# Output projection as seven block products per group (one level of Strassen), with the Fourier gates multiplied as each class is finished

## The diff under test

Tokens of a group are split in two halves, the 1024 input channels into attention (512) and Fourier (512), and the output columns into two halves. Instead of eight block products the projection makes seven (`Y11, S3, S1, S2, Y12, S4, Y22`) of 4 channel blocks x 3 matmuls each. Four of their left operands are sums and differences of token halves, which GpSimd makes in every group (`sum3`, `sum1`, `sum2`, `sum4`); four of their right operands are sums of weight blocks, made once. The seven products go round the eight PSUM banks, and the outputs are put together in the residual rows: two sums (`u2_sum`, `u3_sum`) and five additions out of PSUM on VectorE, four additions of half rows on GpSimd. The attention operand has one buffer (`yin`, `gin`) instead of two, the rows have three buffers that serve for the load of the residual and for the store of the result. The Fourier gates are loaded whole into `y` ahead of the transform, and VectorE multiplies each finished bank by them in place, where ScalarE copied it before.

```diff
+HALF_K = KD // 2
+OPERANDS = 7
+Y11, Y_S3, Y_S1, Y_S2, Y12, Y_S4, Y22 = range(OPERANDS)
+SUMS0 = 3
+SUMS = 4
+READS = 7
+ADDS = 4
...
+def load_att(sp, k, g, att, sem):
 
     half = QB // 2
     blk, slot = divmod(g, 2)
     cols = slice(slot * half, (slot + 1) * half)
     att_v = k.att_dram.rearrange("(f e b) c q -> b e c f q", e=2, b=NQB)
+    for e in range(2):
+        sp.dma_start(att[e * HD:(e + 1) * HD], att_v[blk][e][:, :, cols]).then_inc(sem, 16)
...
+def load_scales(sp, k, g, inv, gate, sem):
+
+    half = QB // 2
+    blk, slot = divmod(g, 2)
+    cols = slice(slot * half, (slot + 1) * half)
     inv_v = k.inv_dram.rearrange("(f e b) q -> b e f q", e=2, b=NQB)
     for e in range(2):
-        rows = slice(e * HD, (e + 1) * HD)
-        sp.dma_start(att[rows], att_v[blk][e][:, :, cols]).then_inc(sem, 16)
-        sp.dma_start(inv[rows], inv_v[blk][e][:, cols].partition_broadcast(HD)).then_inc(sem, 16)
+        sp.dma_start(inv[e * HD:(e + 1) * HD], inv_v[blk][e][:, cols].partition_broadcast(HD)).then_inc(sem, 16)
...
+        W_OF = ("w11", "t3", "t1", "t2", "w21", "w22", "t4")
...
+        def bank(g, j):
+            return out_bank[(OPERANDS * g + j) % len(out_bank)]
...
+            def load_row(t):
+                if t >= 3:
+                    sp.wait_ge(s_row[t % 3], row_stored(t - 3))
+                sp.dma_start(rows[t % 3][:], x_v[t]).then_inc(s_row[t % 3], 16)
+
+            def store_row(t):
+                sp.wait_ge(s_out, t + 1)
+                sp.dma_start(out_v[t], rows[t % 3][:]).then_inc(s_row[t % 3], 16)
 
             sp.wait_ge(s_gacc, KD)
             sp.dma_start(k.final_bc[:], d["final_g"].partition_broadcast(P)).then_inc(s_final, 16)
             sp.wait_ge(s_z, 2 * SUBT)
-            sp.dma_start(w_o_raw[0][:], w_o_v[0]).then_inc(s_w[0], 16)
-            sp.wait_ge(s_z, Z_TILES)
-            load_group(0)
-            sp.dma_start(w_o_raw[1][:], w_o_v[1]).then_inc(s_w[1], 16)
+            for g in range(GROUPS):
+                sp.dma_start(y_flat[g], k.rest_dram[2 * AF + g]).then_inc(s_fg, 16)
+            load_att(sp, k, 0, yin[:], s_att_in)
+            sp.wait_ge(s_wg, 4)
+            load_scales(sp, k, 0, inv[0], gin, s_att_in)
             sp.wait_ge(s_dft, RADIX * GROUPS)
-            load_group(1)
-            for e in range(2):
-                sp.dma_start(x[e][:], x_v[e]).then_inc(s_x[e], 16)
-
+            for t in range(3):
+                load_row(t)
             for g in range(N_OG):
-                if g + 2 < N_OG:
-                    sp.wait_ge(s_ylo, g + 2)
-                    sp.wait_ge(s_yhi, g + 2)
-                    load_group(g + 2)
-                for e in range(2):
-                    t = g * 2 + e
-                    if g + 1 < N_OG:
-                        sp.wait_ge(s_add, t + 1)
-                        sp.dma_start(x[e][:], x_v[t + 2]).then_inc(s_x[e], 16)
-                    if t < TT - 1:
-                        sp.wait_ge(s_out, t + 1)
-                        sp.dma_start(out_v[t], res[e][:]).then_inc(s_ost[e], 16)
-            for n in range(2):
+                if g:
+                    store_row(2 * g - 2)
+                    load_row(2 * g + 1)
+                    store_row(2 * g - 1)
+                if g + 1 < N_OG:
+                    sp.wait_ge(s_gated, 2 * g + 2)
+                    load_scales(sp, k, g + 1, inv[1], gin, s_att_in)
+                if g and 2 * g + 2 < TT:
+                    load_row(2 * g + 2)
+                if g + 1 < N_OG:
+                    sp.wait_ge(s_sums, SUMS0 + SUMS * g + 3)
+                    sp.wait_ge(s_ylo, OPERANDS * g + 1)
+                    load_att(sp, k, g + 1, yin[:], s_att_in)
+            store_row(TT - 2)
+            for n, cols in enumerate((N1, N0)):
                 sp.wait_ge(s_out, TT + n)
-                sp.dma_start(out_v[TT - 1][:, HALVES[n]], res[1][:, HALVES[n]]).then_inc(s_ost[1], 16)
-            for e in range(2):
-                sp.wait_ge(s_ost[e], 16 * (N_OG + e))
+                sp.dma_start(out_v[TT - 1][:, cols], rows[(TT - 1) % 3][:, cols]).then_inc(s_row[(TT - 1) % 3], 16)
+            sp.wait_ge(s_row[(TT - 1) % 3], row_stored(TT - 1) + 16)
+            sp.wait_ge(s_row[(TT - 2) % 3], row_stored(TT - 2))
+            sp.wait_ge(s_row[(TT - 3) % 3], row_stored(TT - 3))
...
+            pool.wait_ge(s_wg, 2)
+            pool.wait_ge(s_dft, 2 * GROUPS)
+            pool.dma_start(tab[1][:], d["dft"][1]).then_inc(s_tab[1], 16)
+            nc.gpsimd.tensor_tensor(w_sum["t1"][:], w_sum["w12"][:], w_sum["w11"][:], ALU.subtract).then_inc(s_sums, 1)
+            pool.wait_ge(s_wg, 4)
+            pool.wait_ge(s_z, Z_TILES)
+            pool.wait_ge(s_sums, 1)
+            nc.gpsimd.tensor_tensor(w_sum["t2"][:], w_sum["w22"][:], w_sum["t1"][:], ALU.subtract).then_inc(s_sums, 1)
+            pool.wait_ge(s_wg, 5)
+            pool.wait_ge(s_sums, 2)
+            nc.gpsimd.tensor_tensor(w_sum["t4"][:], w_sum["w21"][:], w_sum["t2"][:], ALU.subtract).then_inc(s_sums, 1)
+
             for i in range(3):
                 pool.wait_ge(s_tab[i], 16)
-            pool.wait_ge(s_gzero, 2)
-            for t in range(TT):
-                e = t % 2
+
+            def sum3(h):
+                pool.wait_ge(s_gated, 2 * h + 2)
+                if h:
+                    pool.wait_ge(s_prod, slot_free(h, Y_S3))
+                else:
+                    pool.wait_ge(s_dft, 3 * GROUPS)
+                nc.gpsimd.tensor_tensor(y_raw[Y_S3][:], yin[:, :, T0], yin[:, :, T1], ALU.subtract).then_inc(s_sums, 1)
+
+            def sum1(h):
+                if h:
+                    pool.wait_ge(s_prod, slot_free(h, Y_S1))
+                else:
+                    pool.wait_ge(s_y, RADIX * GROUPS)
+                toks = slice(h * OG + P, (h + 1) * OG)
+                nc.gpsimd.tensor_tensor(y_raw[Y_S1][:, 0:2], y_tok[0][:, :, toks], yin[:, 0:2, T1], ALU.add)
+                nc.gpsimd.tensor_tensor(y_raw[Y_S1][:, 2:4], y_tok[1][:, :, toks], yin[:, 2:4, T1],
+                                        ALU.add).then_inc(s_sums, 1)
+
+            def sum2(h):
+                if h:
+                    pool.wait_ge(s_prod, slot_free(h, Y_S2))
+                pool.wait_ge(s_sums, SUMS0 + SUMS * h + 2)
+                nc.gpsimd.tensor_tensor(y_raw[Y_S2][:], y_raw[Y_S1][:], yin[:, :, T0], ALU.subtract).then_inc(s_sums, 1)
+
+            def sum4(h):
+                if h:
+                    pool.wait_ge(s_prod, slot_free(h, Y_S4))
+                pool.wait_ge(s_sums, SUMS0 + SUMS * h + 3)
+                toks = slice(h * OG, h * OG + P)
+                nc.gpsimd.tensor_tensor(y_raw[Y_S4][:, 0:2], y_tok[0][:, :, toks], y_raw[Y_S2][:, 0:2], ALU.subtract)
+                nc.gpsimd.tensor_tensor(y_raw[Y_S4][:, 2:4], y_tok[1][:, :, toks], y_raw[Y_S2][:, 2:4],
+                                        ALU.subtract).then_inc(s_sums, 1)
+
+            def root(t):
                 pool.wait_ge(s_mean, t + 1 if t < TT - 1 else TT + 1)
-                nc.gpsimd.tensor_tensor(rstd[e], mean[e], minus_half, ALU.pow).then_inc(s_rstd, 1)
+                nc.gpsimd.tensor_tensor(rstd[t % 2], mean[t % 2], minus_half, ALU.pow).then_inc(s_rstd, 1)
+
+            def add_p1(g):
+                t = 2 * g
+                pool.wait_ge(s_p1, g + 1)
+                pool.wait_ge(s_row[t % 3], row_loaded(t))
+                part = rows[t % 3][:, N0]
+                nc.gpsimd.tensor_tensor(part, part, p1[:], ALU.add).then_inc(s_add, 1)
+
+            def add_u(g):
+                pool.wait_ge(s_read, READS * g + 3)
+                part = rows[2 * g % 3][:, N1]
+                nc.gpsimd.tensor_tensor(part, part, u2_sum[:], ALU.add).then_inc(s_add, 1)
+                pool.wait_ge(s_read, READS * g + 4)
+                for cols in (N1, N0):
+                    part = rows[(2 * g + 1) % 3][:, cols]
+                    nc.gpsimd.tensor_tensor(part, part, u3_sum[:], ALU.add).then_inc(s_add, 1)
+
+            sum3(0)
+            sum1(0)
+            sum2(0)
+            sum4(0)
+            for g in range(N_OG):
+                if g:
+                    root(2 * g - 1)
+                add_p1(g)
+                if g == 0:
+                    add_u(g)
+                if g + 1 < N_OG:
+                    sum3(g + 1)
+                    sum1(g + 1)
+                    sum2(g + 1)
+                if g:
+                    add_u(g)
+                if g + 1 < N_OG:
+                    sum4(g + 1)
+                root(2 * g)
+            root(TT - 1)
...
+            def copy_p1(g):
+                act.wait_ge(s_prod, OPERANDS * g + 1)
+                if g:
+                    act.wait_ge(s_read, READS * (g - 1) + 4)
+                    act.wait_ge(s_add, ADDS * (g - 1) + 2)
+                nc.scalar.activation(p1[:], bank(g, Y11), ACT.Copy).then_inc(s_p1, 1)
+
+            def squares(t):
+                g, e = divmod(t, 2)
+                act.wait_ge(s_read, READS * g + 6 + e)
```

(258 more changed lines are left out.)

215 lines of the change are left out of this document (104 added, 111 removed).

## What the kernel has to compute

```python
def fourier_mix(u, w_f):
    b, n, _ = u.shape
    ug = u.reshape(b, n, N_FOURIER_GROUPS, FOURIER_GROUP_W).astype(jnp.float32)
    z = jnp.fft.fft2(ug, axes=(1, 3), norm='ortho').real.astype(u.dtype)
    y = jnp.einsum('bngc,gcd->bngd', z, w_f)
    return y.reshape(b, n, FOURIER_W)

def gated_merge(p, attn_out, w_f, w_o):
    ga = p[..., GA0:F0]
    fu = p[..., F0:GF0]
    gf = p[..., GF0:D_IN]
    y = jnp.concatenate([attn_out * jax.nn.silu(ga), fourier_mix(fu, w_f) * jax.nn.silu(gf)], axis=-1)
    return y @ w_o

def reference(x, c, ctx, c_ctx, norm_g, w_mod, b_mod, w_in, q_g, k_g, w_f, w_o, final_g):
    ...
        attn = blocked_gqa(q, jnp.concatenate([k, k_ctx], axis=1), jnp.concatenate([v, v_ctx], axis=1))
        x_new = x + gate[:, None] * gated_merge(p, attn, w_f[l], w_o[l])
    ...
    return rmsnorm(x, final_g)
```

## Where the time went without the edit

| what | before |
|---|---|
| median of the timed runs | 1393.73 us |
| the profiled execution | 1394.52 us |
| its span | 1392.7 us |
| TensorE busy, share of the span | 1355.6 us, 97% |
| VectorE busy | 869.0 us, 62% |
| ScalarE busy | 575.1 us, 41% |
| GpSimd busy | 616.8 us, 44% |
| the chain that ended last: share of TensorE | 87% |
| from 1240 to 1300 us: TensorE, VectorE, ScalarE, GpSimd busy | 60.00, 30.72, 12.54, 2.76 us |

### Its profile

One profiled execution on the slowest core, in us unless ns is written; L12 is line 12 of the kernel. 1 busy time (PEld: TensorE's weight loads), 2 busy tenths in 40 slices (PEclk: granted clock), 3 DMA queues, 4 the chain that ended last, 5 costly groups with the idle time before them and its releaser, 6 DMA issues.

```text
span 1392.7 us, 22322 instructions
## 1 busy us (share of the span) xinstructions
PE 1355.6 (97%) x7878; PEld 921.6 (66%) x7878; DVE 869.0 (62%) x1266; ACT 575.1 (41%) x1063; POOL 616.8 (44%) x309
## 2 busy tenths in 40 slices
PE   6898999999999999999999998999999999999998
PEld 4687885555555554555555454888887888778886
DVE  3597878877777787777778777412322721655452
ACT  3464425545545454554545456232222323522121
POOL 0342218988888899888888883000000000000000
PEclk9999999999999999999999999999999999999999
DMA  9676337110111111011111101922501051687752
GB/s 364 219 217 196 127 97 206 39 31 26 38 30 31 33 39 31 27 38 30 34 30 38 30 19 58 279 81 94 190 37 39 31 227 60 175 231 191 194 155 82
DMA packets 84486, 142.63 MB, mean 102 GB/s; under 512 B 7102, under 2 KB 54342, under 8 KB 83531
## 3 DMA queue, kind: packets, MB, share of 16 engines
q1 hardware_dynamic: 77034, 129.09, 30.3%
q0 software_dynamic: 6672, 12.58, 3.3%
q10 hardware_dynamic: 720, 0.15, 0.1%
HBM read 112.30 MB, written 29.50 MB: 102 GB/s over the span
## 4 chain that ended last, share of the span: by engine, by line
PE 87%; DVE 3%; issue 2%; DMA 2%; ACT 1%; SPq 0%; POOL 0%; DVEq 0%; POOLq 0%; ACTq 0%
PE pv_ps L1599 17%; PE ring_ps L1583 10%; PE ring_ps L1584 9%; PE acc L63 7%; PE acc L64 7%; PE acc L65 7%; PE ring_ps L1527 6%; PE o_ps L63 4%; PE o_ps L65 4%; PE o_ps L64 4%; PE q_ps L63 1%; PE q_ps L64 1%; PE q_ps L65 1%; DMA w_o_raw<-in_w_o 1%; PE kv_ps L63 1%
## 5 line engine op out<-in xcount | busy, mean ns | idle before, releaser
L1309 POOL TENSOR_TENSOR prob_sum<-prob_sum,prob 128x1024 f32<-128x1024 f32 x217 | 528.4, 2436 | 83.5 <-DVE prob_sum L1434 60.7
L1413 DVE TENSOR_REDUCE chunk_max<-ring_ps 128x1 f32<-128x512 f32 x496 | 307.7, 682 | 84.1 <-PE ring_ps L1527 83.0
L1348 ACT ACTIVATE prob<-ring_ps 128x512 f32<-128x512 f32 x576 | 290.1, 631 | 70.9 <-PE ring_ps L1584 70.6
L1599 PE MATMUL pv_ps<-prob,v 128*32 128x512 f32 x2304 | 260.7, 595 | 0.2 <-DVE att L1429 0.2
L1583 PE MATMUL ring_ps<-blk_q_hilo,k_hi 128*128 128x512 f32 x576 | 234.7, 407 | 2.6 <-ACT prob L1348 1.8
L1584 PE MATMUL ring_ps<-blk_q_negm,k_lo 68*128 68x512 f32 x576 | 227.5, 395 | 0.0
L1599 PEld LDWEIGHTS pv_ps<-prob,v 128*32 128x32 f32 x2304 | 68.2, 109 | 149.9 <-issue 134.0
L63 PE MATMUL acc<-hh,w_rest_hi 128*128 128x512 f32 x384 | 151.1, 394 | 1.8 <-DVE hl L98 1.8
L64 PE MATMUL acc<-hl,w_rest_hi 128*128 128x512 f32 x384 | 150.4, 392 | 0.0
L65 PE MATMUL acc<-hh,w_rest_lo 128*128 128x512 f32 x384 | 150.3, 391 | 0.0
L1583 PEld LDWEIGHTS ring_ps<-blk_q_hilo,k_hi 128*128 128x128 f32 x576 | 109.5, 190 | 51.7 <-DVE blk_q_negm L1195 13.8
(11 more groups left out here) (323 smaller groups left out, 1953.7 us busy)
## 6 DMA issues: line engine op xcount, KB each, us to landing
xt_raw<-in_xt SPq DMA_DIRECT2D x16, 512.0 KB, 5.8
x_tok<-in_x SPq DMA_DIRECT2D x16, 512.0 KB, 4.8
blk_q_max<-q_scratch SPq DMA_DIRECT2D x64, 128.0 KB, 2.6
blk_q_hilo<-q_scratch SPq DMA_DIRECT2D x32, 256.0 KB, 2.7
h_raw<-in_xg SPq DMA_DIRECT2D x4, 2048.0 KB, 9.4
rest_scratch<-stage SPq DMA_DIRECT2D x32, 256.0 KB, 2.3
gin<-rest_scratch SPq DMA_DIRECT2D x16, 512.0 KB, 11.0
x_res<-in_x SPq DMA_DIRECT2D x16, 512.0 KB, 5.1
```

Of the source, the lines that this page charges most:

```text
L1309: nc.gpsimd.tensor_tensor(acc_pool[slot][:], acc_pool[slot][:], prob[j][:], ALU.add).then_inc(s_psum, 1)
L1348: nc.scalar.activation(prob[j][:, e * QB:(e + 1) * QB], score_bank(t)[:], ACT.Exp).then_inc(s_exp, 1)
L1413: nc.vector.reduce_max(chunk_max[:, q, c:c + 1], ring[banks[c]][:], X_AXIS).then_inc(s_mfree, 1)
L1599: last = nc.tensor.matmul(pv_ps[row:row + QUAD], k.v[:, 2 * j + e, kvh, half * QUAD:(half + 1) * QUAD], prob[j][:, e * QB:(e + 1) * QB], s ...
```

## On the chip

Run time went up by 8.2%.

The change made the kernel slower: 1508.39 us (median of 4 runs, 1504.72 to 1511.06) against 1393.4 us for the kernel before, a ratio of 1.0817 with a 95% interval from 1.0795 to 1.0838. Slower was forecast, but 1408 us: the loss is 115 us and not 15.

A forecast was written before the change was run, and what follows sets the result against it. TensorE bounded the projection before; with the change a 26 us round of VectorE standing, gating and GpSimd additions would. Start 1208, about 25 for the first group, six rounds 156, about 19 for the last: 1408 us, range 1388 to 1425.

The forecast's parts named there:

- That TensorE's work shrinks by 22 us and does not pay: Output projection: 672 matmuls instead of 768, 19.4 us of TensorE per group instead of 22.2, but VectorE's round takes 26 us.
- That a circle through store and load would hold VectorE in each round: Output projection: attention load waits on row 2g-1's store and row 2g+2's load, so VectorE stands 8.5 us before gating.
- The work of a round: Projection round besides the standing: VectorE 5.0 us, gating 2.45, GpSimd's seven additions and the last operand about 10.
- About 25 through the first group: Projection's start: from 1208 us, about 25 us pass through the first group before the six rounds.
- The end: After the six rounds of the projection: about 19 us for the last group.
- The way to the other side: Projection: loads land much earlier, GpSimd keeps up, TensorE sets the pace, 1375 us; faster by over 0.5% had 0.14.

## Review

### Why the prediction was right in direction and wrong in size

The main cause of the 115 us lost is the order of SyncE's list. The attention operand's load for the next group was sent only after the finished rows had been stored, and behind 1 MB of scales, so VectorE stood 18.6 us in each of six rounds (111.9 us in all) before the gating product. With nothing changed but the place of those loads, ahead of the stores, the standing fell to 4.1 us in all and the kernel took 1406.47 us instead of 1508.39. That the operand has a single buffer, so that its load can't be sent a group earlier, is read from the program; no run tried a second one. The sums below go by the profiled execution, whose span of 1508.9 us lies 101 us above the forecast.

- **That TensorE's work shrinks by 22 us and does not pay** was right. The forecast was one matmul per 0.231 us, 84 instead of 96 per group, so 19.4 us a group. The round took 39.05 us, and TensorE waited for operands. Even with the loads moved the round was 22.1 us, no less than the 22.2 us of the kernel before: the matmuls saved were not on the path that sets the round.
- **That a circle through store and load would hold VectorE in each round** was right in its place and off in its size, and this is the step that failed: "with the issues I estimate 8.5 us in which VectorE stands" measured 18.6, which is 61 of the 101 us. The estimate does not follow from its own rows: 6.9 us is the median of an attention load and not its upper end ("up to 6.9"), and with 3.0 us for the store it makes 9.9 without any issue. And 6.9 was measured where the attention load was sent at the head of a burst; the gates at the end of that burst took 11.0. In the new list the attention load is at the end, and the 1 MB of scales that goes ahead of it is in no term of the sum. In one round the store took 4.4 us, the two attention loads were issued over 4.7 us instead of about 1.3, and the second landed 11.6 us after its issue, since two row loads and the scales had just been sent into the same queue. With the scales alone sent earlier the attention load landed in 4.8 us, the standing was 10.5 us, close to the estimate, and the kernel took 1457.24 us. With the wait for the landed store alone taken away it still took 1500.34. So the term was mis-sized mainly because the queue ahead was left out of it; the slower store is 1.4 of the 10 us.
- **The work of a round**, 17.4 us without the standing (5.0 up to the last scaling, 2.45 for the gating, about 10 for seven GpSimd additions and the last operand), measured 20.4. From the end of the gating to the last addition it was 12.5 us instead of 10: GpSimd's seven additions took 10.4 us and not 8.5 to 9. Instructions of VectorE and of GpSimd with two operands in SBUF took turns; so too the second scaling of a row took 2.3 us instead of 1.28 in each round. With the standing this makes the round 39.05 instead of 26 us, six times 13, or 78 of the 101 us.
- **"About 25 through the first group"** from 1208, a figure with no row behind it, measured 45.8 (to 1253.8 us): 21 of the 101. Of these, 8.8 are a later start, at 1216.9 us; the stretch before the projection was treated as free. VectorE's two gating products for the first group took 4.0 and 5.5 us instead of 1.22, as GpSimd formed sums of weights; the banks of the Fourier transform were read late, and TensorE stood 4.2 us at one of them. Without those sums on GpSimd the products took 1.22 us, and the kernel with the loads moved went from 1406.47 to 1400.24 us. The other 12 are the first group itself, 36.9 us from its first matmul to the last addition. With the loads moved it took 36.5, without the sums 35.9: neither is its cause. VectorE was busy for 50.9 of the 60 us from 1200 to 1260, with low parts of weight blocks and the second group's operands among the first group's; no run took these away, so the cause of the 12 us stays open.
- **The end**, about 19 us after the last round, measured 20.8: the remaining 2.
- **The way to the other side**, loads that land much earlier so that TensorE sets the pace and 1375 us result, did not come even with the loads moved. Then another circle set the round: a row is stored (5.3 us in the round looked at), the next residual row is loaded into its buffer (4.1 us), and VectorE waits for that row (19.9 us in all) before it can add. TensorE has no part in it, and the kernel stayed 0.9% slower than before.

What stays open: of the last 0.9%, no run separated how much is the circle through the rows, how much the turns with GpSimd within a round, and how much the start and the first group. A second attention buffer or a fourth row was not tried.

### What to carry to other kernels

When work is taken from the engine that sets the pace, count what a round of the others is, with its transfers, before counting the saving: here 22 us of matmuls were saved, and loads listed behind a store cost 102. In an in-order list that feeds a loop, send first what the next round needs and last what only has to leave; and price a load by the bytes sent into its queue just ahead of it, not by its median in a kernel that sends it first. Then look for the next circle: with one removed, the wait for a stored row before the next could be loaded set the round. Work handed to GpSimd isn't free for VectorE if both read two operands from SBUF: two products of 1.22 us took 4.0 and 5.5.

### What the runs showed of the hardware

**A load's landing goes by what was sent ahead.** The attention load landed in 11.6 us behind scales and row loads, and in 4.8 without the scales (medians from 1250 to 1400 us). In the kernel before it took 6.9 at the head of its burst, and the gates at the end 11.0. The Trainium skill, "DMA: Bandwidth & Descriptors", section "Queues, rings and completion order", says that each transfer engine consumes the descriptors of a queue in ring order; these runs agree, with 11.6 and 4.8 us.

**VectorE and GpSimd take turns by whole instructions.** GpSimd's list in the change as made, and VectorE's two gating products of the first group in the same stretch:

```profile
1186.55 4.65 POOL L1971 TENSOR_TENSOR wo_t_raw<-wo_w_raw 128x2048 f32<-128x2048 f32 x1
1191.37 5.39 POOL L1975 TENSOR_TENSOR wo_t_raw<-wo_w_raw,wo_t_raw 128x2048 f32<-128x2048 f32 x1 [0.17 <-POOL wo_t_raw L1971]
```

```profile
1188.29 4.00 DVE L2295 TENSOR_TENSOR yin<-yin,inv 128x1024 f32<-128x1024 f32 x1 [0.18 <-DMA gate_bc<-rest_scratch]
1192.33 5.52 DVE L2297 TENSOR_TENSOR yin<-yin,gate_bc 128x1024 f32<-128x1024 f32 x1
```

GpSimd's first subtraction ends at 1191.20, VectorE's product, begun at 1188.29, at 1192.29; the second ends at 1196.76, VectorE's at 1197.85. Both times VectorE ends 1.09 us after GpSimd, about the 1.22 us that the product takes alone: it stood for the rest. Without GpSimd's sums both products took 1.22 us. Multiplications with one operand in PSUM (`y<-acc,y`) kept their 1.0 to 1.1 us, also the one at 1186.96 us, inside GpSimd's first subtraction. The Trainium skill, "GPSIMD Engine Reference", section "Specifications", names contention with VectorE instructions that have two SBUF inputs; the trace agrees, with 4.00 and 5.52 us against 1.22.

**TensorE's clock follows the standing and is not its cause.** Two stretches, of the change as made and with the loads moved (window, length, busy us of TensorE, weight load, VectorE, ScalarE and GpSimd, granted clock, share and rate of transfers):

```profile
1350.00:1400.00 50.00, 21.50 (x84) 17.17 (x84) 21.02 (x28) 8.20 (x16) 14.46 (x14) 0.70 0.33 92
```

```profile
1300.00:1350.00 50.00, 45.16 (x190) 36.24 (x189) 37.43 (x48) 15.81 (x31) 29.91 (x28) 0.97 0.62 169
```

After stands of 17 to 19 us the clock fell towards its lower level of 1.2 GHz, a mean of 0.70 in this stretch; with stands of at most 3.7 us before a group it was 0.97. In the stretch at 0.70 TensorE was waiting for operands for more than half of the time. VectorE's waits from 1254 to 1490 us are for the attention loads (111.9 us), for GpSimd (17.6) and for ScalarE (4.1), and none is for TensorE; so the low clock did not set the round.
